# Forgetting attention: values beside scores, turns beside scores, with longer runs of projections between them

### What does this kernel compute?

```python
def forgetting_attention(h, w_q, k, v, log_fcum, w_o):
    """FoX: logit[t,s] = q_t.k_s / sqrt(d) + F[t] - F[s], F = cumsum log f; causal s <= t."""
    q = (h @ w_q).reshape(bsz, s, N_HEADS, HEAD_DIM).transpose(0, 2, 1, 3) * (HEAD_DIM ** -0.5)
    for i in range(s // Q_BLOCK):
        q0 = i * Q_BLOCK
        kend = q0 + Q_BLOCK
        ...
        logits = jnp.einsum("bhqd,bhkd->bhqk", qb, kb, preferred_element_type=jnp.float32)
        logits = logits + log_fcum[:, :, q0:kend, None] - log_fcum[:, :, None, :kend]
        logits = jnp.where(kpos[None, :] <= qpos[:, None], logits, -jnp.inf)
        p = jax.nn.softmax(logits, axis=-1)
        outs.append(jnp.einsum("bhqk,bhkd->bhqd", p.astype(vb.dtype), vb))
    o = jnp.concatenate(outs, axis=2).transpose(0, 2, 1, 3).reshape(bsz, s, d)
    return o @ w_o
```

### What does the change do?

Only the list of steps changes. The order of the attention steps among themselves stays the same (scores 0, turn 2 of the pair before, values of the pair before, scores 1, turn 0, scores 2, turn 1), and each pair still has 14 `lin` units; they stand in three runs of 6, 5 and 3 in place of seven runs of 2, 2, 2, 2, 2, 3 and 1.

```diff
         for p in range(FOX_PAIRS):
             FOX.append(("scores", p, 0))
-            lin(2)
             if p:
                 FOX.append(("turn", p - 1, 2))
-                lin(2)
+            lin(6)
+            if p:
                 FOX.append(("values", p - 1))
-                lin(2)
-            else:
-                lin(4)
             FOX.append(("scores", p, 1))
-            lin(2)
             FOX.append(("turn", p, 0))
-            lin(2)
+            lin(5)
             FOX.append(("scores", p, 2))
+            FOX.append(("turn", p, 1))
             lin(3)
-            FOX.append(("turn", p, 1))
-            lin(1)
```

### Where does the old version spend its time?

One profiled execution on the slowest core, in us unless ns is written; L12 is line 12 of the kernel. 1 busy time (PEld: TensorE's weight loads), 2 busy tenths in 40 slices (PEclk: granted clock), 3 DMA queues, 4 the chain that ended last, 5 costly groups with the idle time before them and its releaser, 6 DMA issues. The chain is left out here.

```text
span 2213.5 us, 24090 instructions
## 1 busy us (share of the span) xinstructions
PE 2079.5 (94%) x9916; PEld 1687.0 (76%) x9916; DVE 995.9 (45%) x1360; ACT 680.0 (31%) x917; POOL 353.4 (16%) x279
## 2 busy tenths in 40 slices
PE   4999899999989999899999989998887999999988
PEld 3888788888867877678888877886554788888877
DVE  5656744554463454542222254234665332232343
ACT  2222222122233444232222224343333232223242
POOL 2202410001142010330001031010211110001120
PEclk8999799999999999999999987997887999999999
DMA  8554355655322321122233212220000233232230
GB/s 317 191 197 166 118 184 179 209 202 176 110 82 76 106 95 49 57 77 93 84 122 94 72 60 83 80 84 1 1 1 24 92 118 92 86 114 88 73 106 38
DMA packets 181195, 232.17 MB, mean 105 GB/s; under 512 B 5396, under 2 KB 162830, under 8 KB 181086
## 3 DMA queue, kind: packets, MB, share of 16 engines
q1 hardware_dynamic: 179344, 229.56, 31.4%
q10 hardware_dynamic: 1742, 1.08, 0.2%
HBM read 228.49 MB, written 2.13 MB: 104 GB/s over the span
## 5 line engine op out<-in xcount | busy, mean ns | idle before, releaser
L602 PE MATMUL bank<-operand_hi,w_hi 128*128 128x512 f32 x1592 | 630.1, 396 | 13.8 <-issue 7.8
L605 PE MATMUL bank<-operand_hi,w_lo 128*128 128x512 f32 x1592 | 627.6, 394 | 5.6 <-DVE w_lo L1593 5.6
L608 PE MATMUL bank<-operand_lo,w_hi 128*128 128x512 f32 x1592 | 627.6, 394 | 2.5 <-DVE operand_lo L1664 2.1
L1593 DVE TENSOR_TENSOR w_lo<-w_raw,w_hi 128x2048 fp32r<-128x2048 f32 (+2 forms) x170 | 369.4, 2174 | 574.0 <-ACT w_hi L1129 561.8
L1129 ACT ACTIVATE w_hi<-w_raw 128x2048 fp32r<-128x2048 f32 (+2 forms) x170 | 297.6, 1751 | 275.0 <-PE bank L608 167.3
L602 PEld LDWEIGHTS bank<-operand_hi,w_hi 128*128 128x128 f32 x1592 | 303.7, 191 | 78.9 <-issue 14.2
L605 PEld LDWEIGHTS bank<-operand_hi,w_lo 128*128 128x128 f32 x1592 | 303.8, 191 | 70.7 <-DVE w_lo L1593 7.6
L608 PEld LDWEIGHTS bank<-operand_lo,w_hi 128*128 128x128 f32 x1592 | 303.2, 190 | 71.2 <-DVE operand_lo L1664 5.4
L2261 POOL TENSOR_TENSOR hidden_lo<-scratch,hidden_hi 128x512 fp32r<-128x512 f32 x80 | 102.2, 1299 | 1018.4 <-DVE scratch L1751 809.7
L605 PE MATMUL bank<-hidden_hi,w_lo 128*128 128x512 f32 x656 | 255.9, 390 | 4.7 <-DVE w_lo L1593 4.7
L602 PE MATMUL bank<-hidden_hi,w_hi 128*128 128x512 f32 x656 | 257.6, 393 | 1.0 <-ACT w_hi L1129 1.0
(11 more groups left out here) (332 smaller groups left out, 2143.8 us busy)
## 6 DMA issues: line engine op xcount, KB each, us to landing
mod_raw<-in_w_ada_dram SPq DMA_DIRECT2D x42, 1024.0 KB, 5.6
w_raw<-in_ffn_w_gate_dram SPq DMA_DIRECT2D x22, 1024.0 KB, 5.3
w_raw<-in_ffn_w_up_dram SPq DMA_DIRECT2D x22, 1024.0 KB, 5.3
w_raw<-in_conv_w_in_dram SPq DMA_DIRECT2D x12, 1024.0 KB, 5.3
w_raw<-in_ffn_w_down_dram SPq DMA_DIRECT2D x16, 768.0 KB, 4.4
w_raw<-in_w_in_dram SPq DMA_DIRECT2D x12, 1024.0 KB, 5.4
w_raw<-in_w_gate_dram SPq DMA_DIRECT2D x11, 1024.0 KB, 5.3
w_raw<-in_w_up_dram SPq DMA_DIRECT2D x11, 1024.0 KB, 5.3
```

Of the source, the lines that this page charges most:

```text
L602: e.matmul(bank, wh[:, k, c], hi[k], start=first, stop=False)
L605: e.matmul(bank, wl[:, k, c], hi[k], start=False, stop=False)
L608: ins = e.matmul(bank, wh[:, k, c], lo[k], start=False, stop=stop and last)
L1593: e.tensor_tensor(w_lo[i % 2][:, 0:n], w_raw[i % 3][:, 0:n], w_hi[i % 2][:, 0:n].bitcast(F32), ALU.subtract).then_inc(*mark(lo_cut, "lo", i))
```

### How long did it take before?

| | before |
|---|---|
| median of three runs | 2211.28 us (2210.29 to 2215.21) |
| the profiled execution's own time | 2215.31 us |
| its span | 2213.5 us |
| PE matmul busy | 2079.5 us, 94% of the span |
| PE weight load busy | 1687.0 us, 76% |
| DVE, ACT, POOL busy | 45%, 31%, 16% |
| mean granted TensorE clock | 0.946 |

### What was predicted before the run?

The prediction took TensorE as the bound in the pairs of heads. Its terms, 4 us for turn 0 plus 15 for the cuts minus 4 for switches, made 15 us slower: 2226 us, range 2212 to 2234.

### What happened to the run time?

Slower: a run takes 0.85% more time than it did.

| | before | after |
|---|---|---|
| median | 2210.81 us (2210.29 to 2215.21, 4 runs) | 2229.91 us (2229.49 to 2233.02, 4 runs) |
| ratio, 95% interval | | 1.0085 (1.0068 to 1.0102) |
| the profiled execution's own time | 2215.31 us | 2229.64 us |
| its span | 2213.5 us | 2227.8 us |

A forecast was written before the change was run, and what follows sets the result against it.

The forecast's parts named there:

- cuts ahead of divisions, with slow matmuls: Pairs of heads: three new TensorE stalls of 2.5 to 3.4 us, each with 2 us of slow matmuls; 15 us slower.
- turn 0 behind the low part of values: Turn 0 in seven pairs: waits about 0.55 us each for DVE's division, which scores 1 does not cover; 4 us slower.
- fewer switches: TensorE, pairs of heads: four fewer runs a pair save switches between projections and attention steps, about 0.5 us a pair; 4 us.
- The other side: Pairs of heads: longer runs cover early cuts, turn 0's wait is absorbed, only saved switches stay; 2207 us, no separate chance given.

### Why was the prediction right?

Three operations matter here. A cut splits a weight tile into a high part (on ACT) and a low part (on DVE); a division, on DVE, finishes a group of attention weights; a turn is the transposes on TensorE that need this division. The main cause is shown: the longer runs of projections put the cuts of three more weight tiles just ahead of a division that TensorE waits for at its next turn, with too few projections left to cover them. The change took 1.0085 times the kernel before (1.0068 to 1.0102). With TensorE's new order kept and only those three cuts placed elsewhere on ACT and DVE, it was 1.0027 (1.0013 to 1.0040), and the pairs of heads took 11.9 us less than after the change; with the old order on TensorE and only the three cuts moved to the bad places, 1.0061 (1.0044 to 1.0079), and the pairs of heads took 12.2 us more than before. The forecast was 2226 us in a range of 2212 to 2234; measured were 2229.91 us.

The sum, term by term, over the pairs of heads, which grew from 168.01 to 181.74 us, by 13.7 us:

| term | predicted | in the traces |
|---|---|---|
| cuts ahead of divisions, with slow matmuls | +15 | +12.0: waits +8.7, half clock +3.3 |
| turn 0 behind the low part of values | +4 | +3.6: seven waits, 4.4 us, less one of 0.82 us (pair 2, behind a cut) that went |
| turn 0 of pair 0 | not seen | +1.4 |
| fewer switches | -4 | -3.2, as what is left |

The three terms of the sum held as mechanisms, but the closeness of the total is in part luck: the cuts were put 3.0 us and turn 0 0.4 us too high, while pair 0 was missing by 1.4 us and the switches were credited with 0.8 us too much, and these misses partly cancel.

- **The cuts were to stall three more pairs for 2.5 to 3.4 us each.** They did, in the three pairs that the count of units gives: 2.56 us in pair 3, 3.90 in pair 5 (above the 3.4), 2.81 in pair 6; with 0.44 us more in pair 4, and 1.04 us of pair 6 already waited before, that is 8.7 us. That pair 6 waited already was in the trace before and was not read. What bars the way is order: the division's inputs were ready, and DVE idled ahead of a cut whose high part ACT had not made, 4.05 us in pair 5. The Trainium skill's page "PSUM — Partial Sum Buffer", section "Engine vs sequencer instructions", says that the queues of ScalarE, VectorE and GpSimdE are "strict FIFO"; the trace agrees, the division in pair 5 starting at 853.75 us, as the cut ends, though the exponentials were done at 848.43.
- **Each stall was to cost 2 us more in slow matmuls.** The granted clock behind the waits of pairs 3, 4 and 5 was 0.67, 0.66 and 0.72 over 5.0 to 5.6 us, where 1.00 stood ahead of the first of them; the loss, length times what is missing to 1.00, is 1.7, 1.7 and 1.6 us. Pair 4 had one of 1.7 us before (0.74 over 6.5 us), so 3.3 us are new. Behind the wait of pair 6 the clock stayed at 1.00: here the sum had a stall's slow matmuls too many.
- **Turn 0 was to wait 0.55 us in seven pairs, since DVE divides behind the low part of values.** It waited 0.62 us in six and 0.70 us in one. With the division put ahead of the low part on DVE alone, all seven waits went, and the pairs of heads took 4.2 us less, though turn 0 still followed scores 1 directly. Standing side by side made no wait of its own there.
- **Switches saved were to give 4 us.** With the three cuts placed elsewhere and the division put ahead of the low part, both on ACT and DVE alone, the waits were about those of before (4.7 us against 4.3), and the pairs of heads took 164.98 us, 3.0 us less than before; the whole kernel was 0.9978 of before (0.9967 to 0.9989). There are 30 fewer runs, and the first projection matmul of a run took 0.38 us against 0.28 for its follower, which gives the same 3.0 us. So the order on TensorE is a gain, and what the change lost came from the order that the same list forces on ACT and DVE.
- **Not foreseen:** pair 0 had eight projections between its first scores and its first turn and has six now; that turn waits 1.37 us, and did not wait before. Here, too, a cut of 2.29 us stands ahead of the division; the eight covered it.
- **The other side, that exponentials and cuts run early enough,** was wrong at its first condition. In pair 5 ACT had to wait for TensorE to finish the tile before, whose buffer the cut fills: the cut began at 849.55 us, and TensorE's run of projections was over at 849.66. In pair 3 the cut stood behind the exponentials on ACT: it began at 801.35, as they ended, and the run was over at 802.81. ACT's and DVE's parts together take 4.2 us.

What stays open: medians give a difference of 19.1 us and the two traces 14.3. The profiled execution before took 2215.31 us against a median of 2210.81, and the traces do not show where its 4.5 us went. Its mean granted clock was 0.946; in the later runs of the same kernel it was 0.950 at 2210.01 us and 0.945 at 2218.48 us, so the clock may have a part in it.

### What carries over to other kernels?

When several engines walk one list of steps, a step moved for one of them moves for all: before lengthening a run, look at what else sits at its steps (here a cut of 1.9 us on ACT and 2.3 us on DVE) and which later step of another engine waits behind it. Give side work a place of its own on each engine, behind the operation that the busiest engine waits for next: here that turned a loss of 0.85% into a gain of 0.22%. Where a period of 14 steps meets one of 16, the bad place wanders, so count the coincidences over the whole loop and not in one round.

### What did the hardware show?

The length of a wait did not settle whether TensorE's clock fell behind it. In the changed kernel a wait of 2.56 us in pair 3 was followed by a granted clock of 0.67 over 5.2 us; with DVE's division alone put ahead of the low part of values, the same wait of 2.56 us was followed by 1.00 over 5.5 us. A wait of 2.46 us in the changed kernel was followed by 1.00 over 4.6 us; one of 2.37 us, in the kernel before with three cuts alone moved, by 0.73 over 5.5 us. The share of the DMA engines does not tell them apart either, 0.85 and 0.84 (windows: stretch, length, PE busy and count, clock, DMA share, GB/s; first behind the wait of 2.56 us that no fall followed, then behind the one of 2.37 us):

```profile
807.00:812.50 5.50, 5.27 (x40) 1.00 0.85 272
```

```profile
808.00:813.50 5.50, 5.50 (x32) 0.73 0.84 282
```

The Trainium skill's page "TensorE: Matmul & The Clock Gate", section "What's actually happening", has the throttled state as the default that activity releases, and says of a kernel's start that the number of slow matmuls varies from run to run. The readings here are of waits, not of a start; behind a wait the traces show a variation of the same kind, the same 2.56 us being followed by 0.67 or by 1.00. A fall costs 1.5 to 1.7 us here, so with one to four long waits a kernel's runs can differ by some microseconds; that this makes the spread of 2210 to 2218 us in the kernel before was not tested. On record is only that the mean granted clock of the 17 later runs of that kernel goes with their time, from 0.950 at 2210.01 us to 0.945 at 2218.48 us.
